# Two weight tiles per tile of x at the start of FFN1, and three pieces in place of two at the end of FFN2

**Trace summary.** How to read it: one execution, slowest core, us unless ns; L and a number is a source line. 1 busy time by engine, 2 the same in 40 slices (tenths; PEclk the granted TensorE clock), 3 DMA queues, 4 the chain that set the end, 5 groups by cost and what they waited for, 6 DMA issues and landing times.

```text
span 760.3 us, 11868 instructions; the slowest of 8 cores (757.9 to 760.3 us)
## 1 busy us (share of the span) xinstructions
PE 748.5 (98%) x4414; PEld 680.6 (90%) x4414; DVE 637.1 (84%) x885; ACT 403.2 (53%) x639; POOL 306.2 (40%) x212
## 2 busy tenths in 40 slices
PE   7999999999999999999999999999999999999996
PEld 5789999999999999999999998989887777678885
DVE  3889989998989898989797788799668778799996
ACT  3644464444343434353535355552267777688885
POOL 0348886868686868685968600000000000000000
PEclk9999999999999999999999999999999999999999
DMA  8347140404030403131312376694229998899992
GB/s 248 117 141 229 47 158 10 156 12 141 27 139 28 140 28 124 44 112 56 110 58 92 104 220 226 217 287 156 61 71 302 333 299 285 293 319 316 321 317 93
DMA packets 41697, 122.29 MB, mean 161 GB/s; under 512 B 3880, under 2 KB 4008, under 8 KB 41384
## 3 DMA queue, kind: packets, MB, share of 16 engines
q1 hardware_dynamic: 38304, 111.95, 45.6%
q10 hardware_dynamic: 3336, 9.59, 4.3%
HBM read 121.00 MB, written 3.15 MB: 163 GB/s over the span
## 4 chain that ended last, share of the span: by engine, by line
PE 91%; DVE 4%; DMA 2%; issue 2%; ACT 1%; SPq 0%; DVEq 0%; ACTq 0%
PE ps L670 26%; PE ps L672 26%; PE ps L671 26%; PE ps L726 3%; PE ps L857 2%; PE ps L929 1%; DMA x<-x_in 1%; PE ps L1010 1%; DVE w_lo L505 1%; DMA w_raw<-weights 1%; PE ps L1095 1%; ACT w_hi L1165 1%; PE ps L987 1%; PE ps L1043 0%; PE ps L1120 0%
## 5 line engine op out<-in xcount | busy, mean ns | idle before, releaser
L670 PE MATMUL ps<-s_hi,f_hi 128*128 128x320 f32 x560 | 173.2, 309 | 0.0
L672 PE MATMUL ps<-s_hi,f_lo 128*128 128x320 f32 x560 | 172.9, 309 | 0.0
L671 PE MATMUL ps<-s_lo,f_hi 128*128 128x320 f32 x560 | 172.9, 309 | 0.0
L569 POOL TENSOR_TENSOR f_lo<-w_raw,f_hi 128x512 fp32r<-128x512 f32 x84 | 122.5, 1472 | 22.1 <-ACT f_hi L1174 22.0
L670 PE MATMUL ps<-hid_hi,f_hi 128*128 128x320 f32 x352 | 109.5, 311 | 0.6 <-DVE x L1760 0.3
L672 PE MATMUL ps<-hid_hi,f_lo 128*128 128x320 f32 x352 | 108.7, 309 | 0.0
L671 PE MATMUL ps<-hid_lo,f_hi 128*128 128x320 f32 x352 | 108.7, 309 | 0.0
L670 PEld LDWEIGHTS ps<-s_hi,f_hi 128*128 128x128 f32 x560 | 105.1, 188 | 0.1
L671 PEld LDWEIGHTS ps<-s_lo,f_hi 128*128 128x128 f32 x560 | 105.1, 188 | 0.1
L672 PEld LDWEIGHTS ps<-s_hi,f_lo 128*128 128x128 f32 x560 | 105.1, 188 | 0.0
L505 DVE TENSOR_TENSOR w_lo<-w_raw,w_hi 128x1024 fp32r<-128x1024 f32 x75 | 90.5, 1221 | 7.3 <-ACT w_hi L1165 5.9
(11 more groups left out here) (232 smaller groups left out, 1476.1 us busy)
## 6 DMA issues: line engine op xcount, KB each, us to landing
w_raw<-weights SPq DMA_DIRECT2D x153, 512.0 KB, 6.9
w_wide<-weights SPq DMA_DIRECT2D x54, 512.0 KB, 10.2
x<-x_in SPq DMA_DIRECT2D x8, 320.0 KB, 9.1
bias_rows<-rel_ext ACTq DMA_DIRECT2D x1, 2560.0 KB
bias<-bias_rows ACTq DMA_DIRECT2D x8, 320.0 KB, 7.1
gates<-b_gate ACTq DMA_DIRECT2D x1, 1536.0 KB, 10.9
mem_tok<-mem_in ACTq DMA_DIRECT2D x1, 1024.0 KB, 7.5
w_raw<-weights SPq DMA_DIRECT2D x2, 256.0 KB, 5.3
```

The lines of the kernel that those rows point to most:

```text
L569: nc.gpsimd.tensor_tensor(f_lo[:, f_slot(p), :], whole_piece(p)[0], f_hi[:, f_slot(p), :].bitcast(F32), ALU.subtract).then_inc(f_lo_done, 1)
L670: nc.tensor.matmul(dst, sh, mh, start=start, stop=False)
L671: nc.tensor.matmul(dst, sh, ml, start=False, stop=False)
L672: return nc.tensor.matmul(dst, sl, mh, start=False, stop=stop)
```

**Old kernel.**

| What | Before |
|---|---|
| median of 3 runs | 761.48 us (761.17 to 761.58) |
| the profiled execution's own time | 762.09 us |
| its span (slowest of 8 cores) | 760.3 us (others from 757.9) |
| TensorE matmul busy | 748.5 us, 98% |
| VectorE, ScalarE, GpSimd busy | 637.1, 403.2, 306.2 us |
| chain that ended last | PE 91%, DVE 4%, DMA 2%, issue 2%, ACT 1% |
| moved by DMA | 122.29 MB, mean 161 GB/s |

**Task.**

```python
def rms_norm(x, g):
    return x * lax.rsqrt(jnp.mean(x * x, axis=-1, keepdims=True) + EPS) * g

def swiglu_ffn(h, w_up, w_down):              # D_FF = 2816
    a, b = jnp.split(h @ w_up, 2, axis=-1)
    return (jax.nn.silu(a) * b) @ w_down

x = x + 0.5 * swiglu_ffn(rms_norm(x, ffn1_norm), ffn1_w_up, ffn1_w_down)
h = rms_norm(x, mix_norm)
...                       # convolution, chunked attention and memory branches, gated and summed to y
x = x + y @ w_out
x = x + 0.5 * swiglu_ffn(rms_norm(x, ffn2_norm), ffn2_w_up, ffn2_w_down)
return rms_norm(x, final_norm)
```

**Patch.** The first transfer of x carries the norm's weight in front of it; the separate transfer of that weight is gone. The first two weight units come in pieces between the tiles of x, and `up_first` multiplies both with each tile of x as it comes, in place of one. The row blocks are rounded and cut in another order, by chunks (`ROWS_AT`), partly ahead of the later tiles of x and with the additions of squares at other places. The row totals and the spreading of the factors stand two tiles of x later in TensorE's queue. In FFN2 the last 512 output columns are two pieces of 256, the second of them in bank 4; each matmul of 512 columns for them becomes two of 256. The end goes over three pieces (512, 256, 256 columns), and VectorE scales 640 columns of the output and ScalarE 384, where each had 512.

```diff
@@ -85,6 +85,8 @@
 TOTAL_COLS = 4
+LAST = BANK // 2
+ON_DVE = 640
 
...
@@ -127,14 +129,14 @@
 
-ROW_LO_VECTOR = tuple(range(STRASSEN))
-ROW_ORDER = (0, 1, 2, 3, 4, 5, 6)
-
-TWO_ROWS = [m for m in range(STRASSEN) if len(ROW_SUMS[m]) > 1]
-
-
-C_FFN1, C_MIX, C_MEM = 0, KT, 2 * KT
-C_DW = 3 * KT
+
+ROWS_AT = ((0, 0), (5, 0), (0, 1), (5, 1), (2, 0), (2, 1), (1, 0), (1, 1), (3, 0), (3, 1), (4, 0), (4, 1), (6, 0), (6, 1))
+
+TWO_ROWS = [m for m, chunk in ROWS_AT if len(ROW_SUMS[m]) > 1 and chunk == 0]
+
+
+C_MIX, C_MEM = 0, KT
+C_DW = 2 * KT
 C_DWB = C_DW + CT * TAPS
...
@@ -333,9 +335,11 @@
 
-        x_region = region(size([P, KT, LOC]))
+
+        x_region = region(size([P, KT]) + size([P, KT, LOC]))
         into = x_region()
-        x = into("x", [P, KT, LOC])
+        x_gain = into("x_gain", [P, KT + KT * LOC])
+        gain, x = x_gain[:, 0:KT], x_gain[:, KT:KT + KT * LOC].rearrange("p (k c) -> p k c", k=KT)
         into = x_region()
...
@@ -483,9 +486,14 @@
         gained_out, out_done, out_done_act = sem("gained_out"), sem("out_done"), sem("out_done_act")
+        last_half = sem("last_half")
 
         def bias_of(h):
             return bias_2[:] if h % BIASES == 2 else bias[:, h % BIASES, :]
+
+
+        LAST_PIECES = ((slice(0, BANK), 0, bank(0)), (slice(BANK, BANK + LAST), 1, bank(1)[:, 0:LAST]),
+                       (slice(BANK + LAST, D), 5, bank(4)[:, 0:LAST]))
 
...
@@ -586,7 +586,10 @@
 
-                sp.dma_start(x[:, k, :], a["x_in"][k]).then_inc(x_loaded[k], 16)
+                if k == 0:
+                    sp.dma_start(x_gain[:, 0:KT + LOC], a["first_in"]).then_inc(x_loaded[0], 16)
+                else:
+                    sp.dma_start(x[:, k, :], a["x_in"][k - 1]).then_inc(x_loaded[k], 16)
 
...
@@ -605,13 +608,22 @@
 
-            load_rows(0)
-            sp.dma_start(w_raw[:, 0, 0:PIECE], a["weights"][0][:, 0:PIECE]).then_inc(first_loaded, 16)
-            load_rows(1)
-            sp.dma_start(w_raw[:, 0, PIECE:UNIT], a["weights"][0][:, PIECE:UNIT]).then_inc(w_loaded[0], 16)
-            for k in range(2, KT):
+            def load_first(s, i):
+
+                cols = slice(i * PIECE // 2, (i + 1) * PIECE // 2)
+                sp.dma_start(w_raw[:, s, cols], a["weights"][s][:, cols]).then_inc(first_loaded[s][i], 16)
+
+            for k in range(KT):
                 load_rows(k)
-            for f in range(1, F_UNITS):
+                if k < 2:
+                    load_first(k, 0)
+                elif k == 2:
+                    load_first(0, 1)
+                    load_first(1, 1)
+                elif k < 5:
+                    sp.dma_start(w_raw[:, k - 3, PIECE:UNIT],
+                                 a["weights"][k - 3][:, PIECE:UNIT]).then_inc(w_loaded[k - 3], 16)
+            for f in range(2, F_UNITS):
                 if f >= F_RAW:
...
@@ -634,7 +646,7 @@
             sp.wait_ge(out_done, 1)
-            sp.dma_start(y_out[:, 0:BANK], out[:, 0:BANK]).then_inc(y_stored, 16)
+            sp.dma_start(y_out[:, 0:ON_DVE], out[:, 0:ON_DVE]).then_inc(y_stored, 16)
             sp.wait_ge(y_stored, 32)
...
@@ -714,29 +723,41 @@
                 s, half = DIRECT[n]
-                if n == 4:
-                    row_totals()
-                elif n == 5:
-                    spread_factors()
-                elif n == 6:
+                if n == 6:
                     pe.wait_ge(rstd_done, 1)
                 if half == 0:
                     f_raw_wait(pe, s)
                 for k in range(KT):
+                    if (n, k) == (4, 2):
+                        row_totals()
+                    elif (n, k) == (5, 2):
+                        spread_factors()
                     mm = nc.tensor.matmul(bank(n)[:, 0:HN], w_raw[:, s, k * P:(k + 1) * P],
                                           gained[:, k, half * HN:(half + 1) * HN], start=k == 0, stop=k == KT - 1)
                 mm.then_inc(direct_done, 1)
 
             def up_first():
 
-                pe.wait_ge(first_loaded, 16)
+                def meet(s, k):
+                    if k in (0, 2):
+                        pe.wait_ge(first_loaded[s][k // 2], 16)
+                    elif k == KT // 2:
+                        f_raw_wait(pe, s)
+                    for half in range(2):
+                        mm = nc.tensor.matmul(bank(2 * s + half)[:, 0:HN], w_raw[:, s, k * P:(k + 1) * P],
+                                              gained[:, k, half * HN:(half + 1) * HN], start=k == 0, stop=k == KT - 1)
+                    return mm
+
+
                 for k in range(KT):
-                    if k == KT // 2:
-                        f_raw_wait(pe, 0)
                     pe.wait_ge(gained_done[k // (KT // 2)], k % (KT // 2) + 1)
-                    for half in range(2):
-                        mm = nc.tensor.matmul(bank(half)[:, 0:HN], w_raw[:, 0, k * P:(k + 1) * P],
-                                              gained[:, k, half * HN:(half + 1) * HN], start=k == 0, stop=k == KT - 1)
+                    mm = meet(0, k)
+                    if k == KT - 1:
+                        mm.then_inc(direct_done, 2)
+                    if k == 1:
+                        meet(1, 0)
+                    if k >= 1:
+                        mm = meet(1, k)
                 mm.then_inc(direct_done, 2)
...
@@ -809,7 +830,7 @@
             up_first()
-            for n in range(2, len(DIRECT)):
+            for n in range(4, len(DIRECT)):
                 up_direct(n)
...
@@ -1128,9 +1149,14 @@
                     lo_wait(pe, u)
-                    for i in range(2):
-                        mm = step(bank(c), both(hid2t_hi, hid2t_lo, ALL, g % 2, i), weight(u, i * BANK, BANK),
-                                  g == 0 and i == 0, g == GROUPS - 1 and i == 1)
+
+                    for b, cols in ((0, slice(0, BANK)),) if c == 0 else ((1, slice(0, LAST)), (4, slice(LAST, BANK))):
+                        for i in range(2):
+                            mm = step(bank(b)[:, 0:cols.stop - cols.start], both(hid2t_hi, hid2t_lo, ALL, g % 2, i),
+                                      weight(u, i * BANK + cols.start, cols.stop - cols.start),
+                                      g == 0 and i == 0, g == GROUPS - 1 and i == 1)
+                        if (g, b) == (GROUPS - 1, 1):
+                            mm.then_inc(last_half, 1)
                     mm.then_inc(w_used, 1)
...
@@ -1210,8 +1236,6 @@
 
-            gain = slice(C_FFN1, C_FFN1 + KT)
-            act.dma_start(params[:, gain], a["params"][:, gain]).then_inc(gain_loaded, 16)
             act.wait_ge(const_ready, 3)
...
@@ -1242,29 +1266,31 @@
 
-            def round_rows_1(m):
-                for chunk in range(2):
+            rows_rounded = [0]
+
+            def round_rows_1(count):
+                for m, chunk in ROWS_AT[rows_rounded[0]:rows_rounded[0] + count]:
                     if m in TWO_ROWS:
                         act.wait_ge(row_sum_done, 2 * TWO_ROWS.index(m) + chunk + 1)
                     else:
                         act.wait_ge(gained_done[ROW_SUMS[m][0][0]], 2 * chunk + 2)
                     copy(s_hi[:, m, 2 * chunk:2 * chunk + 2, :], whole_rows(m, chunk), s_hi_done)
+                rows_rounded[0] += count
 
             first_squares(0)
-            round_rows_1(0)
+            round_rows_1(4)
             first_squares(1)
             first_squares(2)
-            act.dma_start(params[:, KT:N_PAR], a["params"][:, KT:N_PAR]).then_inc(params_loaded, 16)
+            act.dma_start(params[:], a["params"]).then_inc(params_loaded, 16)
             first_squares(3)
-            round_rows_1(1)
-            round_rows_1(2)
-            round_rows_1(3)
+            round_rows_1(4)
             row_deviation()
             load_table(ACT.Silu)
-            round_pieces(4)
-            round_rows_1(4)
+            round_rows_1(2)
             act.wait_ge(rstd_spread, 1)
             copy(rstd1[:], ps[:, 6 * BANK:6 * BANK + LOC], rstd_done)
+            round_pieces(4)
+            round_rows_1(2)
 
...
@@ -1563,12 +1587,17 @@
             load_table(ACT.Sqrt)
-            for c in range(2):
-                own_square(1, c)
-            own_deviation(1)
-            act.wait_ge(gained_out, 2)
+            for i, (s, at_col, _) in enumerate(LAST_PIECES):
+                act.wait_ge(res_done, 2 + i + 1)
+                nc.scalar.activation(junk[:, s], x_tok[:, s], ACT.Square,
+                                     accum_out=xcol[:, 1, at_col:at_col + 1]).then_inc(res_sq_done, 1)
+            act.wait_ge(res_sum_done, 3)
+            act.wait_ge(res_sq_done, 2 + len(LAST_PIECES))
+            nc.scalar.activation(xcol[:, 1, 3:4], xcol[:, 1, 5:6], ACT.Sqrt, bias=xcol[:, 1, 6:7],
+                                 scale=1.0 / D).then_inc(res_std_done, 1)
+            act.wait_ge(gained_out, len(LAST_PIECES))
             act.wait_ge(res_rstd_done, 2)
-            s = slice(BANK, 2 * BANK)
+            s = slice(ON_DVE, D)
```

(97 more changed lines are left out.)

**Estimate beforehand.** The prediction took TensorE, busy 98% of the span, to bound the kernel. It summed -4.4 us (start) + 0.8 (FFN2) + 0.0 (end) = -3.6 us, giving 757.9 us, range 756.2 to 759.8.

**Effect.** The kernel needs nearly the same time, 0.33% less.

The changed kernel takes 0.9967 of the time of before (95% interval 0.9955 to 0.9979). With 761.64 us for the kernel before in the same measurement, that is 759.1 us, 2.5 us less. In some executions, of either kernel, a few or all cores were granted a lower TensorE clock whatever the kernel did, so the ratio leaves those executions out, the first four experiments, made on a chip where every execution of every kernel showed a lower clock on all its cores, are set beside the kernel before on that chip (802.02 us), and the last three are read on the cores that kept the full clock.

A forecast was written before the change was run, and what follows sets the result against it.

The forecast's parts named there:

- the prediction's first step: Start: two weight tiles per tile of x fill about 4.05 us of gaps; all later TensorE work moves up, 4.4 us saved.
- the moved row work of VectorE: Start: about 3 us more VectorE work ahead of the last scaled tile, about 20.5 us; TensorE, occupied until about 22, shouldn't wait.
- Size of the start: Start of the kernel, first two weight tiles: 4.4 us saved.
- FFN2's halved matmuls: FFN2: 66 matmuls of 512 columns become 132 of 256; 1.4 us by the 0.128 us rate, taken as 0.8 us cost.
- The end: Last add and square: shorter pieces save about 0.3 us each, last add starts about a microsecond later; 0.0 net, within 0.4.

The follow-up runs named there:

- the first four experiments: Whole change with the old end, 800.37 us; kernel before with the new end, 802.70; whole change without sharing, 806.14; kernel before with sharing only, 803.91.
- the last three: Kernel before with sharing and later GpSimd, 760.85 us; also squares and totals moved, 761.75; whole change with separate norm's weight and old end, 756.2.

**Why the prediction was right in its total, and where its steps missed.**

The forecast was 757.9 us (756.2 to 759.8); 759.1 was measured, with a gain of 2.5 us for 3.6 forecast.

**Main cause.** The kernel is faster because TensorE no longer idles in the first weight tile. It had gaps of about 4 us there, waiting for the tiles of x. With two weight tiles on each tile of x these gaps are filled: two tiles are done at 24.3 us in place of 27.9 (medians of eight cores), the seven-product part (the scheme of the later groups) begins at 43.5 us in place of 47.15, 3.65 us earlier, and from there to FFN2's down matmuls the time is the same as before, 621.8 to 622.6 us. With everything changed but the sharing taken out, the kernel took 806.14 us on a chip where the kernel before took 802.02. So the prediction's first step, that gaps filled at the start move all later work up, holds, but only under a condition that it didn't see.

**The condition, which the prediction missed.** It took the moved row work of VectorE as a cost of 3 us that TensorE's backlog hides, and the sharing as enough by itself. The runs show VectorE as the second limit. The sharing alone took 803.91 us beside 802.02: TensorE stood up to 2.5 us for the totals of the squares and up to 3.8 us for the diagonals that spread the norm's factors. With GpSimd's work moved behind the diagonals, full-clock cores still took 2.2 us more than before, part of it because three of four fell to half the clock after a wait of 1.2 to 1.3 us. With the squares and factors earlier in VectorE's queue as well, and the totals later in TensorE's, both waits were gone and the seven-product part began at 43.7 to 45.3 us (42.6 to 44.7 in the changed kernel), but TensorE stood in it, for 3.8 us between 44 and 62 us on core 1, since VectorE reached the first hidden product at 51.0 to 52.6 us in place of 44.9 to 47.25; full-clock cores took 3.1 us more than before. With only the order of VectorE's row work changed on top of that, so that the fifth block's lies among the arrivals of x, where VectorE had idle time (15.3 to 16.5 us busy of the first 25, for 11.2 to 12.8 without), full-clock cores took 2.4 us less than before, though the norm's weight came in a transfer of its own. The order of the row work was what kept the gain, not a price for it.

**Size of the start.** Forecast 4.4 us, measured 3.65 on the median core and 3.0 between the slowest ones. The gap was read on the slowest core of before. After, the slowest core is another one: there VectorE twice stood 1.6 us for a tile of x, the last was scaled at 21.97 us where 20.5 was forecast, and about 2 us of gaps stayed (19.2 us for 17.2 us of matmuls, 64 x 0.269), where the prediction had said that TensorE shouldn't wait. The metric is the slowest of eight cores, and the cores differ by when their x arrives.

**FFN2's halved matmuls.** Forecast +0.8 us, measured nothing: a 256-column matmul followed the other at 0.114 us, half of a 512-column one (0.235), and FFN2's down matmuls up to the last weight unit took 82.1 to 82.6 us for 82.3 to 82.5 before. The forecast took a rate of 0.128 us from the 256-column matmuls of the memory keys; in the trace these follow each other at 0.117 us (median), and two pauses, 1.3 us together, were counted as if they were matmul time.

**The end.** Forecast 0.0, measured +0.6 us in the traces: 4.45 us from the last unit's first matmul to the last scaling, for 3.83 before. With FFN2's pieces and the end alone changed, it was 4.48 us and the kernel took 802.70 us beside 802.02, a difference within the spread of the runs. Smaller pieces shorten the last add (0.69 to 0.42 us) and its square, but VectorE runs in order, and with the middle piece it has an add, a multiplication and a wait for ScalarE's square between the last matmul and the last add. The prediction named this order and put it at the same size as the saving; it is larger.

The misses of FFN2 and the end nearly cancel (0.8 forecast for both together, 0.6 measured), by luck, which is part of why the total came out well; the difference to the forecast is that of the start.

**What to carry to other kernels.**

When TensorE waits for arriving inputs, let each arrival feed more than one weight tile; but then list what the helper engines must have done by the new, earlier time, and put it into their own idle time while the inputs arrive. Filling TensorE's gaps without that gave a slower kernel in all three variants tried here. An in-order engine at the end of a kernel is helped by smaller pieces only if the extra piece's work and waits don't stand ahead of the last one. Read gaps on every core, not only on the slowest.

**What the runs showed of the hardware.**

Five VectorE tensor_scalar operations of 128x128 in float32 took 1.07 us by themselves and 5.23 us beside GpSimd's subtractions, one passing per subtraction; on two cores of the same run where GpSimd began 0.9 and 1.9 us later they took 1.07 us. GpSimd pays as well: on one of these two cores its first subtraction took 4.23 us in place of 1.24 to 1.5, while VectorE ran additions and subtractions with two inputs. Gaps cost TensorE more than their length on some cores. With the sharing alone, the granted clock stood at 0.50 (1.2 GHz) from 29 to 31 us on a core that had waited 2.2 us shortly before, while two cores that had waited 2.1 and 2.5 us at the same place kept 1.00. In the kernel before, it stood at 0.50 from 12 to 14 us on cores 2 and 4, whose TensorE had been busy for 0.84 and 0.92 us of the 2 us ahead of that; but core 0, busy for 0.77 us of the same 2 us, kept 1.00, as did the other five. In the changed kernel, where the gaps are smaller or gone, all eight cores kept 1.00 from 6 to 36 us. So a small part of the gain is clock on those two cores, by an estimate from the clock missing in three stretches of 2 us at most (0.15 + 0.50 + 0.21) x 2 us = 1.7 us; on core 0, the slowest before, which kept 1.00, none of the gain is clock.
